# Mean of squares on all partitions at seven norms of a fused transformer kernel

## The diff under test

At a0, cq, ck, f0, f1, f2 and e the mean of squares is made by one product for all tokens: `whole_sums` takes the column of 1/1024 (or 1/384, 1/256 for the latents) spread over 128 columns as the weights and `acc` as the moving operand, so the mean of each token comes out on all 128 partitions of the bank, in a row. ScalarE's root and VectorE's reciprocal then work on the whole row of 256 to 272 columns; the reciprocal writes `rows` directly (for cq and ck the bank, where the latents' scaling reads it). The row products, and the copy to `rows`, are gone at these places. cq and ck get their epsilon as a bias of the root in place of a product. f2 and e go over from the guess to the root, and with it come four table loads on ScalarE: to the root's table during wout's third unit and before down2, back to Silu's after f2's root, and to Sigmoid's after e's. `rms("e")` and this load stand ahead of the high parts of the third gate unit. TensorE's wait for the unit matrix (`ident_in`) moves from a0 to the attention.

```
+WHOLE_ROWS = ("a0", "cq", "ck", "f0", "f1", "f2", "e")
+BY_SQRT = ("a1", "post0", "fpost0", "post1", "fpost1", "out")
...
+            def mean_of(what):
+                return over[:, what:what + 1].to_broadcast([P, P])
+
+            def whole_sums(name, after, last_chunk=True, late=(DC - 1,)):
+                T = NORM_TOKENS.get(name, SEQ)
+                pe.wait_ge(*done(*after) if isinstance(after, tuple) else done(after))
+                last = nc.tensor.matmul(bank[NORM_BANK][:, 0:T], mean_of(OVER_D), acc[:, 0, 0:T], start=True, stop=not last_chunk)
+                for k in late if last_chunk else ():
+                    if k == DC - 1:
+                        last_sums(name)
...
             def chunk_sums(name, k):
...
+                if name in WHOLE_ROWS:
+                    return nc.tensor.matmul(bank[NORM_BANK][:, 0:T], mean_of(OVER_D), src, start=False, stop=k == DC - 1)
...
-                norm_sums(sums_name, f"{sums_name} acc {DC - 2}", squares(0, T), True)
-                unit(n0 + 1, T, us, second_unit_ready if l == 1 else u_ready("f0") if l == 0 else None, None if l == 2 else lambda: norm_rows(sums_name, token_rows(R_BANK, T)),
-                     first_low=f"{sums_name} next low",
-                     between={DC - 2: lambda: norm_rows(sums_name, token_rows(R_BANK, T))} if l == 2 else {})
+                whole_sums(sums_name, f"{sums_name} acc {DC - 2}")
+                unit(n0 + 1, T, us, second_unit_ready if l == 1 else u_ready("f0") if l == 0 else None,
+                     first_low=f"{sums_name} next low")
...
+                nc.tensor.matmul(bank[NORM_BANK][:, 0:T1], mean_of(what), latent_sq[j], start=True, stop=True)\
+                    .then_inc(*S.step(f"{name} sums"))
...
+                to = src if name in WHOLE_ROWS else nt[0:w, 0:n]
+                if name in ("cq", "ck"):
+                    nc.scalar.activation(to, src, ACT.Sqrt, bias=eps_col[:, :]).then_inc(*S.step(f"{name} rms"))
...
+            rms("e")
+            load_table(ACT.Sigmoid)
             for u in range(4):
                 n = FIRST_UNIT["pgate"] + u
...
+                if name in WHOLE_ROWS:
+                    T = NORM_TOKENS.get(name, SEQ)
+                    dve.wait_ge(*done(f"{name} rms"))
+                    dve.wait_ge(*S.now())
+                    to = bank[NORM_BANK][:, 0:T] if name in ("cq", "ck") else rows[:, 0:T]
+                    nc.vector.reciprocal(to, bank[NORM_BANK][:, 0:T]).then_inc(*S.step(f"{name} rows"))
+                    return
```

More of the change, by code:

```diff
@@ L628, in blocks_in_turn @@
                     last.then_inc(products, 1)
+            def mean_of(what):
[7 more added lines that the diff above has]
+                        last_sums(name)
+                    else:
+                        chunk_sums(name, k)
+                if not last_chunk:
+                    last.then_inc(*S.step(f"{name} sums"))
             def norm_sums(name, after, squares, last_chunk=False, over_what=None, late=(DC - 1,)):
@@ L660, in chunk_sums, with last_sums @@
                 return last
-            def last_sums(name, n):
-                chunk_sums(name, n, DC - 1).then_inc(*S.step(f"{name} sums"))
+            def last_sums(name):
+                chunk_sums(name, DC - 1).then_inc(*S.step(f"{name} sums"))
             def norm_rows(name, outs, first=0, signal=None):
@@ L795, in _ @@
                     parts_ready(n)
-                    norm_sums("a0", f"a0 acc {DC - 1}", squares(0, T1))
+                    whole_sums("a0", f"a0 acc {DC - 1}", False)
                 if k >= DC - 2:
@@ L818, in latent_sums @@
                 pe.wait_ge(*done(f"latent squares {j}"))
[L819 to L824, removed]
+                nc.tensor.matmul(bank[NORM_BANK][:, 0:T1], mean_of(what), latent_sq[j], start=True, stop=True)\
+                    .then_inc(*S.step(f"{name} sums"))
             unit(n + 1, T1, (uh, ul), u_ready("a0"), first_low="second unit low",
-                 between={6: lambda: latent_sums("cq", 0, OVER_Q), 7: lambda: norm_rows("cq", latent_rows(R_BANK))})
+                 between={6: lambda: latent_sums("cq", 0, OVER_Q)})
             unit(n + 2, T1, (uh, ul))
@@ L1174, in _ @@
             unit(n, T, us, u_ready("e"))
-            norm_sums("e", f"e acc {DC - 2}", squares(0, T), True)
-            unit(n + 1, T, us, None, lambda: norm_rows("e", token_rows(R_BANK, T)))
+            whole_sums("e", f"e acc {DC - 2}")
+            unit(n + 1, T, us)
             unit(n + 2, T, us)
@@ L1182, in _ @@
                     spare_products(n + 3, 5)
-                chunk_sums("out", len(squares(0, T)), k)
+                chunk_sums("out", k)
             spare_products(n + 3, 9)
-            last_sums("out", len(squares(0, T)))
+            last_sums("out")
             spare_products(n + 3, 5)
@@ L1236, in square, with rms @@
                 nc.scalar.activation(sq[:, (c if k is None else k) % 2, 0:T], src, ACT.Square).then_inc(*sem_and_1)
-            def rms(name, n):
+            def rms(name, n=None):
                 act.wait_ge(*done(f"{name} sums"))
-                w = norm_height(name)
-                nc.scalar.activation(nt[0:w, 0:n], bank[NORM_BANK][0:w, 0:n], ACT.Sqrt).then_inc(*S.step(f"{name} rms"))
+                w = P if name in WHOLE_ROWS else norm_height(name)
+                src = bank[NORM_BANK][0:w, 0:NORM_TOKENS.get(name, SEQ) if name in WHOLE_ROWS else n]
+                to = src if name in WHOLE_ROWS else nt[0:w, 0:n]
+                if name in ("cq", "ck"):
+                    nc.scalar.activation(to, src, ACT.Sqrt, bias=eps_col[:, :]).then_inc(*S.step(f"{name} rms"))
+                else:
+                    nc.scalar.activation(to, src, ACT.Sqrt).then_inc(*S.step(f"{name} rms"))
             def load_table(func):
@@ L1385, in _ @@
             nc.scalar.activation(wh[0][:, cols], first_weights[:, cols], ACT.Copy).then_inc(high_parts, 1)
-            high(1, first="second unit", middle=lambda: rms("a0", 3))
+            high(1, first="second unit", middle=lambda: rms("a0"))
             act.wait_ge(tables_in, 48)
@@ L1407, in _ @@
             latent_squares(range(QC))
-            rms("cq", 3)
+            rms("cq")
             def uqn_high(i):
@@ L1943, in _ @@
                 .then_inc(*S.step())
-            latents_out(range(QC), "cq rows", bank[R_BANK][:, 0:T1])
+            latents_out(range(QC), "cq rows", bank[NORM_BANK][:, 0:T1])
             n = FIRST_UNIT["uqn"]
@@ L1971, in _ @@
             norm("ck", 3)
-            latents_out(range(QC, QC + KC), "ck rows", bank[NORM_BANK][:, P:P + T1])
+            latents_out(range(QC, QC + KC), "ck rows", bank[NORM_BANK][:, 0:T1])
             dve.wait_ge(*S.now())
```

43 lines of the change are left out of this document (23 added, 20 removed).

## The program it belongs to

```
def rmsnorm(x, g):
    xf = x.astype(jnp.float32)
    y = xf * lax.rsqrt(jnp.mean(xf * xf, axis=-1, keepdims=True) + NORM_EPS)
    return (y * g.astype(jnp.float32)).astype(x.dtype)

# layer 0: a = rmsnorm(h) -> w_dqkv -> c_q, c_kv, k_rope; c_q = rmsnorm(c_q), c_kv = rmsnorm(c_kv)
#          -> w_uq, w_ukv -> attention of 16 heads -> w_o
# layer 1: windowed means of rmsnorm(h) -> w_group
# both:    h = h + rmsnorm(m); f = conv_ffn(rmsnorm(h)); h = h + rmsnorm(f)
# third:   rmsnorm(h) -> w_in -> gated linear attention and a convolution -> w_out
#          rmsnorm(h) -> w_gate_upffn -> silu(a) * b -> w_down
#          rmsnorm(h) -> w_ple_gate -> sigmoid gate; last an rmsnorm of h
```

## Baseline

| | |
|---|---|
| median of 3 runs | 898.21 us (897.73 to 898.43) |
| span of the profiled execution | 896.4 us |
| around its span, against the median | 1.8 us |
| TensorE busy | 882.7 us, 98% of the span |
| VectorE busy | 675.9 us, 75% |
| ScalarE busy | 503.2 us, 56% |
| GpSimd busy | 163.6 us, 18% |

### One profiled run, no edit

One profiled execution on the slowest core, in us unless ns is written; L12 is line 12 of the kernel. 1 busy time (PEld: TensorE's weight loads), 2 busy tenths in 40 slices (PEclk: granted clock), 3 DMA queues, 4 the chain that ended last, 5 costly groups with the idle time before them and its releaser, 6 DMA issues.

```text
span 896.4 us, 19632 instructions
## 1 busy us (share of the span) xinstructions
PE 882.7 (98%) x7222; PEld 857.7 (96%) x7222; DVE 675.9 (75%) x1167; ACT 503.2 (56%) x853; POOL 163.6 (18%) x158
## 2 busy tenths in 40 slices
PE   9999999999999999999999999999999999999997
PEld 8977889999999998899999999999999999999997
DVE  7768459999994446999999544889888788875556
ACT  6777665666665347766666535554455444444443
POOL 0029530000001004200000003200032333313312
PEclk9999999999999999999999999999999999999999
DMA  7652134545455631354456454344434555564441
GB/s 251 197 126 88 58 132 158 177 181 187 167 213 184 236 152 47 107 189 182 180 187 223 168 204 158 118 166 141 141 142 171 196 188 185 186 229 176 170 141 48
DMA packets 25778, 146.81 MB, mean 164 GB/s; under 512 B 3040, under 2 KB 9216, under 8 KB 10496
## 3 DMA queue, kind: packets, MB, share of 16 engines
q1 hardware_dynamic: 25584, 145.99, 46.0%
q10 hardware_dynamic: 144, 0.13, 0.0%
HBM read 142.84 MB, written 1.05 MB: 161 GB/s over the span
## 4 chain that ended last, share of the span: by engine, by line
PE 94%; DVE 3%; ACT 1%; DMA 1%; issue 1%; POOL 0%; SPq 0%; DVEq 0%; POOLq 0%
PE bank L519 27%; PE bank L520 26%; PE bank L521 26%; PE bank L868 2%; PE bank L1091 1%; PE bank L884 1%; PE bank L657 1%; PE bank L672 1%; PE bank L902 1%; PE bank L640 1%; PE bank L812 1%; DMA k_heads<-w_dq_dram 1%; PE bank L1048 1%; PE bank L557 1%; PE bank L551 1%
## 5 line engine op out<-in xcount | busy, mean ns | idle before, releaser
L519 PE MATMUL bank<-u_high,w_high 128*128 128x256 f32 (+2 forms) x1318 | 376.6, 286 | 2.7 <-ACT u_high L1254 1.2
L520 PE MATMUL bank<-u_low,w_high 128*128 128x256 f32 (+2 forms) x1318 | 374.1, 284 | 0.0
L521 PE MATMUL bank<-u_high,w_low 128*128 128x256 f32 (+2 forms) x1318 | 373.0, 283 | 0.0
L519 PEld LDWEIGHTS bank<-u_high,w_high 128*128 128x128 f32 x1318 | 248.9, 189 | 5.7 <-ACT m L1226 1.7
L520 PEld LDWEIGHTS bank<-u_low,w_high 128*128 128x128 f32 x1318 | 248.6, 189 | 0.0
L521 PEld LDWEIGHTS bank<-u_high,w_low 128*128 128x128 f32 x1318 | 248.4, 188 | 0.0
L1675 DVE TENSOR_TENSOR w_low<-raw,w_high 128x1024 fp32r<-128x1024 f32 (+6 forms) x106 | 181.2, 1710 | 88.9 <-ACT w_high L1208 87.4
L1208 ACT ACTIVATE w_high<-raw 128x1024 fp32r<-128x1024 f32 (+6 forms) x115 | 179.9, 1565 | 66.8 <-PE bank L521 62.5
L519 PE MATMUL bank<-x_high,w_high 128*128 128x256 f32 (+1 forms) x592 | 167.9, 284 | 0.4 <-DVE x_low L2257 0.3
L521 PE MATMUL bank<-x_high,w_low 128*128 128x256 f32 (+1 forms) x592 | 168.2, 284 | 0.0
L520 PE MATMUL bank<-x_low,w_high 128*128 128x256 f32 (+1 forms) x592 | 167.3, 283 | 0.0
(11 more groups left out here) (290 smaller groups left out, 1140.4 us busy)
## 6 DMA issues: line engine op xcount, KB each, us to landing
raw<-w_up_dram SPq DMA_DIRECT2D x66, 1024.0 KB, 4.8
raw<-w_down_dram SPq DMA_DIRECT2D x24, 1408.0 KB, 5.9
raw<-w_gin_c_dram SPq DMA_DIRECT2D x4, 1536.0 KB, 6.7
raw<-w_wo_dram SPq DMA_DIRECT2D x4, 1024.0 KB, 5.4
raw<-w_wout_dram SPq DMA_DIRECT2D x4, 1024.0 KB, 4.7
raw<-w_pgate_dram SPq DMA_DIRECT2D x4, 1024.0 KB, 4.8
raw<-w_gin_v_dram SPq DMA_DIRECT2D x2, 1024.0 KB, 4.7
raw<-w_gin_g_dram SPq DMA_DIRECT2D x2, 1024.0 KB, 5.5
```

Source lines behind the costliest of these rows:

```text
L519: nc.tensor.matmul(out, hi, rhi, start=start, stop=False)
L520: nc.tensor.matmul(out, hi, rlo, start=False, stop=False)
L521: return nc.tensor.matmul(out, lo, rhi, start=False, stop=stop)
```

## A guess before measuring

TensorE sets the pace, but its next units wait for VectorE with next to no cover. Delays 2.9 + 0.3 + 1.4 + 0.75 - 0.1 + 0.85 = 6.1 us on 898.2 give 904.3 us, range 897.3 to 907.8.

## Measured

New time over old: 1.0067, so slower.

The changed kernel takes 904.19 us (median of 4 runs, 903.82 to 904.78), the kernel before 898.14 (4 runs, 897.73 to 898.43). The ratio is 1.0067, with a 95% interval of 1.0055 to 1.0079: slower by 6.05 us. The forecast was 904.3. The total fits closer than its working does: 1.4 us of it come from a rival that had a chance of 0.06, and about 1.0 us was taken off again by three stretches that the prediction does not mention.

A forecast was written before the change was run, and what follows sets the result against it.

The forecast's parts named there:

- What bounds it: Whole kernel: TensorE sets the pace, but its next units wait for VectorE's pieces with gaps of 0.1 to 0.4 us.
- TensorE's saving: All seven norms: at most 4.6 us less TensorE work; rival that it shows, 893.6 us, wholly or by half 0.11.
- r: VectorE's reciprocal of a whole row of 272 columns: 2.0 us, between 1.8 and 2.9, low end 0.43.
- a0 and cq: First norms up to the third projection: delay 2r - 1.1 = 2.9 us, r being the whole-row reciprocal's time.
- The clock: Rival, third projection: after TensorE's new waits the first 18 products run at 1.2 GHz, 2.3 us more, 906.6; chance 0.06.
- ck: Key latents' norm: delay r - 1.7 = 0.3 us, as the low weights of the unit after next come later.
- f0: Norm ahead of up0's third unit: low weights end later behind the reciprocal, delay r - 0.6 = 1.4 us.
- f1: Second half of up1's second unit: restart at 369.5 + r, delay r - 1.25 = 0.75 us.
- f2: Norm f2: quick root's nine VectorE steps go, root and table load come; 0.1 us won, whatever r is.
- e: Third gate unit: root and table load delay the high weights; delay 0.85 us, whatever r is up to 2.9.
- The quick reciprocal: Rival, all norms: the reciprocal is as quick as an ordinary operation, 0.43 us; 897.7, no change; chance 0.14.

The follow-up runs named there:

- e10: Kernel before with the change at f0 and f1 alone, the row multiplied by one instead of its reciprocal; 897.38 us, ratio 0.9991.
- e5: Full change plus twelve unused float32 128x128 products filling TensorE's wait ahead of the third projection; 903.08 us, ratio 1.0052.
- e9: Kernel before with the change at f2 and e alone, at e high weights ahead of root and load, low weights ahead of reciprocal; 897.41 us.
- e4: Full change with all seven rows multiplied by one instead of the reciprocal; median 898.80 us, six runs 896.95 to 897.84, six 899.77 to 903.57.
- e1: Kernel before with the change at a0, cq and ck alone; 901.89 us, ratio 1.0042.
- e7: Full change, at e the next high weights ahead of root and table load, low weights ahead of the reciprocal; 905.13 us, ratio 1.0081.
- e8: Full change with rows multiplied by one instead of the reciprocal, rotated keys' spreading issued only once value weights landed; 901.13 us, ratio 1.0035.
- e11: Full change with twelve spare TensorE products, and at cq the rope rows ahead of the reciprocal; 902.57 us, ratio 1.0049.
- e6: Full change reordered: low weights ahead of reciprocal at a0, f0, f1, e; rope rows at cq; high weights ahead of root at e; 906.39 us.

## Afterwards

### Why the prediction held, and where it missed

**What bounds it.** Right: TensorE's busy time fell by 4.5 us and the kernel got slower, and seven of the eight waits above are for VectorE. Even with the quick row operation of e10, from f0's sums to f1's, TensorE's saving shows nothing.

**The size of r.** 1.86 us for 272 columns, 1.76 for 256; I took 2.0 and kept 1.8 as the lower of two guesses. The rough reading of a few ns between small forms gave 6 ns a column; 6.3 were measured. The Trainium skill (VectorE: DVE Perf Modes, First, the fixed hardware budget) gives the operation a repeat count of 8; an estimate from that, with the 1 ns of the other operations, is 2.3 us. The rows say 1.86, and the measurement decides. e10 shows at f0 and f1 that this one duration is the cause.

**a0 and cq.** Forecast 2.9, measured 2.14. With r = 1.86 the term is 2.6, and the sums at a0 began 0.33 us earlier in this execution, at 14.34 for 14.67. The mechanism was right and the size near it.

**The clock.** This is the step that failed. The sum has nothing for it. The rival was there, at the right place, but with 0.06, because the trace before has no wait of that length. It came in the profiled execution, and its measured size is 1.39 us (1.5 against e5) where I had 2.3: the stretch at the lower level held 15 products of the projection (0.10 us lost on each), not 18 at 0.13. e5 takes it away and finds 1.2 us; without it the kernel comes out at about 903.

**Why the total fits so well.** The terms of the sum come to 2.14 + 0.39 + 1.44 + 0.81 - 0.24 + 1.04 = 5.6 us in the traces, for 6.1. The clock adds 1.4 and the down projections take 1.0 off, and neither was in the sum. That these two nearly cancel is luck: the mechanism of the delays was right, but that 904.3 came within 0.1 us is not owed to the sum.

**ck.** 0.3 forecast, 0.39 measured. **f0.** 1.4 forecast, 1.44 measured, but not only where I put it: TensorE also stops 0.87 us in the middle of the second unit, for VectorE's low parts of the inputs behind the reciprocal. **f1.** 0.75 forecast; with down0 and down1 taken out 0.62 at the restart and 0.19 behind it, 0.81 together.

**f2.** -0.1 forecast. Between the sums of f2 and e every kernel with the change there takes 187.8 us for 188.4, but 0.39 of these 0.63 us are the down projection, so f2 itself is -0.24. The row products and the nine steps of the quick root are gone, and GpSimd's part, which comes late as I said (TensorE waits 0.65 us for it), costs a little less than they did. Which of the two weighs how much was not separated.

**e.** 0.85 forecast at the next high weights, 0.84 measured, and the tail adds 0.2. e9 shows that the order there is the cause; it moves the high weights on ScalarE and the low weights on VectorE at once, and which of the two counts for how much was not separated. A table load is 1.28 us, and ScalarE's next instruction starts 1.29 us after it (873.14 and 874.43), as in the earlier trace rows. The Trainium skill (ScalarE: Activation LUTs, What ACT_TABLE_LOAD costs) states a drain of 1.38 us beside the load. The rows after show none either.

**The rivals.** The quick reciprocal was excluded by the rows, and the lower six of e4 land on the number worked out for it. TensorE's saving did not come through in any of the kernels.

What stays open: why single executions of most kernels with a changed start scatter by 3 to 7 us. A late landing of the value weights (2.8 us lost in e1's attention stage) and a longer stretch at the lower clock (1.1 us more in e7 than in the full change) were both seen; e8 removed the first in one execution and the scatter stayed. The ten executions of e5 and e11, where TensorE has no wait ahead of the third projection, lie within 0.6 us in each kernel, with mean clocks of 0.998 and 0.999. That speaks for the clock as a part of the scatter, and does not prove it. That the reciprocal causes the loss at a0 and cq rests on e4's trace and on its lower six times. Why the down projections run 1.0 us slower in the kernel before is open too.

### What to carry to other kernels

Before an operation on a few columns is widened to a row, take its duration per column from two narrow forms: a reciprocal costs some six times as much a column as an ordinary operation, and the product and copy that it makes needless were cheaper. Work taken from an engine ahead of its wait only makes the wait longer, and on TensorE a longer wait can cost a second time, by the clock behind it; so add the saving to the wait before judging whether the clock will hold. When two traces are set side by side, look also at stretches that the change does not touch: here they differ by 1.0 us, as much as some of the terms. Moving a long operation back in a queue helps only if its result is awaited later than what it lets pass.

### What the runs showed of the hardware that was not expected

TensorE's clock fell to its level of 1.2 GHz behind waits of 2.9 us (0.50 to 0.57 granted over the next 3.4 us and more), behind the 3.07 us in e4 (0.52), and behind ones of 2.0 and 1.9 us in e6 (0.51 over 3.3 us, 0.67 over 5 us), but not behind 1.47 us in e4, 1.44 us behind ck in the kernel after, or 0.87 and 1.19 us at f0. The stretch at the lower level was 3.4 us in one execution and 5.8 us in another with the same code at that place. A float32 product of 272 columns with one stationary column spread over 128 took 0.34 us until the next product at a0 and cq and 0.25 at ck, and that next one 0.32 instead of 0.13. The 1 MB of the value weights, beside a transfer of about the same size issued 0.4 us behind it, landed after 5.7 to 12.8 us; in e8, without it, after 5.2.
